# Modulation rows summed by one VectorE instruction of 1024 columns instead of four of 256

## The edit

`SEGS`, the number of pieces in which a row of 1024 columns is multiplied and summed, goes from 4 to 1. The partial sums in `part` shrink from four for each row to one, and the reduction in `take` runs over one element.

```diff
-        SEGS = 4
+        SEGS = 1
```

## The program it belongs to

```python
def adaln(cvec, w, b):
    mod = jax.nn.silu(cvec) @ w + b
    return jnp.split(mod, 6, axis=-1)
...
m_ctx = adaln(c_ctx, w_mod[l], b_mod[l])
m_lat = [m[:, None, :] for m in adaln(c, w_mod[l], b_mod[l])]
hp = modulate(rmsnorm(xp, norm1_g[l]), m_ctx[0], m_ctx[1])
...
xp = xp + m_ctx[2] * out_p
xs = xs + m_lat[2] * out_s
```

## The kernel as it stood

| | before |
|---|---|
| median of 3 runs | 3119.05 us (3117.54 to 3120.02) |
| profiled execution: own time, span | 3119.82 us, 3118.0 us |
| mean granted TensorE clock | 0.947 |
| PE busy | 2794.0 us (90%) |
| DVE busy | 1394.4 us (45%) |
| ACT busy | 832.1 us (27%) |
| POOL busy | 727.8 us (23%) |
| DVE L217, products into PSUM, x448 | 248.0 us, mean 616 ns |

### Its profile

One profiled execution on the slowest core, in us unless ns is written; L12 is line 12 of the kernel. 1 busy time (PEld: TensorE's weight loads), 2 busy tenths in 40 slices (PEclk: granted clock), 3 DMA queues, 4 the chain that ended last, 5 costly groups with the idle time before them and its releaser, 6 DMA issues. The chain is left out here.

```text
span 3118.0 us, 41354 instructions
## 1 busy us (share of the span) xinstructions
PE 2794.0 (90%) x16562; PEld 2658.8 (85%) x16562; DVE 1394.4 (45%) x2937; ACT 832.1 (27%) x1235; POOL 727.8 (23%) x279
## 2 busy tenths in 40 slices
PE   6994886969999999999589996889699999999995
PEld 4994775969999999999479995549699999999994
DVE  6996885672322222223445554543623222222235
ACT  4112665052111111111442222541521111111114
POOL 1551123142112211111231112332421122111110
PEclk9996998979999999999799997999899999999997
DMA  5433100412111111110223335304021111111101
GB/s 229 144 120 78 21 8 33 173 58 81 41 40 40 40 50 44 40 40 0 114 77 142 142 123 203 105 19 176 34 81 41 40 40 41 51 43 40 40 0 61
DMA packets 59395, 225.92 MB, mean 72 GB/s; under 512 B 7136, under 2 KB 20128, under 8 KB 49696
## 3 DMA queue, kind: packets, MB, share of 16 engines
q1 hardware_dynamic: 57712, 224.07, 20.3%
q10 hardware_dynamic: 1584, 0.51, 0.1%
HBM read 190.47 MB, written 29.88 MB: 71 GB/s over the span
## 5 line engine op out<-in xcount | busy, mean ns | idle before, releaser
L420 PE MATMUL ps<-hh,wi_hi 128*128 128x384 f32 x2112 | 710.3, 336 | 8.9 <-POOL hl L335 4.6
L421 PE MATMUL ps<-hl,wi_hi 128*128 128x384 f32 x2112 | 709.5, 336 | 0.0
L422 PE MATMUL ps<-hh,wi_lo 128*128 128x384 f32 x2112 | 709.4, 336 | 0.0
L802 DVE TENSOR_TENSOR hid<-ps,hid 128x384 f32<-128x384 f32 x132 | 73.4, 558 | 1048.6 <-ACT hid L712 1019.3
L420 PEld LDWEIGHTS ps<-hh,wi_hi 128*128 128x128 f32 x2112 | 399.0, 189 | 12.8 <-POOL hl L335 5.6
L421 PEld LDWEIGHTS ps<-hl,wi_hi 128*128 128x128 f32 x2112 | 399.4, 189 | 0.0
L422 PEld LDWEIGHTS ps<-hh,wi_lo 128*128 128x128 f32 x2112 | 399.2, 189 | 0.0
L712 ACT ACTIVATE hid<-ps 128x384 f32<-128x384 f32 x132 | 65.0, 493 | 1178.1 <-PE ps L422 1178.1
L792 DVE SCALAR_TENSOR_TENSOR x<-ps,mod,x 128x128 f32<-128x128 f32 (+1 forms) x704 | 327.3, 513 | 77.7 <-PE ps L422 72.9
L735 POOL TENSOR_TENSOR wi_lo<-raw_in,wi_hi 128x2048 fp32r<-128x2048 f32 x44 | 202.5, 4604 | 681.4 <-ACT wi_hi L703 681.4
L421 PE MATMUL ps<-hid_lo,wo_hi 128*128 128x384 f32 x1056 | 353.0, 334 | 0.0
(11 more groups left out here) (231 smaller groups left out, 3983.2 us busy)
## 6 DMA issues: line engine op xcount, KB each, us to landing
raw_in<-in_w_ffn_in_dram SPq DMA_DIRECT2D x44, 1024.0 KB, 4.7
wmt<-in_w_mod_t_dram SPq DMA_DIRECT2D x80, 512.0 KB, 3.6
raw_out<-in_w_ffn_out_dram SPq DMA_DIRECT2D x22, 1024.0 KB, 4.7
gla_spill<-turn SPq DMA_DIRECT2D x24, 576.0 KB, 2.8
raw<-in_w_in_odd_dram SPq DMA_DIRECT2D x24, 512.0 KB, 3.9
wm<-in_w_mod_dram SPq DMA_DIRECT2D x16, 512.0 KB, 11.3
raw<-in_w_in_even_dram SPq DMA_DIRECT2D x16, 512.0 KB, 4.4
x<-in_x_dram SPq DMA_DIRECT2D x4, 1152.0 KB, 9.6
```

The costliest lines, as they stand in the source:

```text
L420: pe.matmul(acc, w_hi, in_hi, start=first, stop=False)
L421: pe.matmul(acc, w_hi, in_lo, start=False, stop=False)
L422: return pe.matmul(acc, w_lo, in_hi, start=False, stop=last)
L802: dve.tensor_tensor(hid[:, t], ps[:, 2 * t + 1, 0:CW], hid[:, t], ALU.mult).then_inc(hid_done, 1)
```

## A guess before measuring

The prediction took the kernel to be bound by TensorE (90% busy), with most VectorE savings slack. Gains at the first stage's end and in attention's output projection gave 3119.05 - 3.7 - 1.4 = 3114.0 us, range 3111.5 to 3118.0.

## On the chip

Run time stayed within half a per cent, down by 0.23%.

| | before | after |
|---|---|---|
| median | 3116.96 us (12 runs, 3110.96 to 3120.39) | 3110.44 us (12 runs, 3102.42 to 3114.6) |
| ratio, 95% interval | | 0.9977 [0.9967, 0.9986] |
| DVE busy | 1394.4 us | 1294.6 us |
| POOL busy | 727.8 us | 747.2 us |
| DVE L217 into PSUM | x448, mean 616 ns | x112, mean 1574 ns |

The kernel is 6.5 us faster by the medians, 0.23% by the ratio.

The account below looks back on a forecast made before the run.

Parts of the forecast that it names:

- the end of the first stage: First place: VectorE's modulation ends after ScalarE's last eviction; brought about level, the stage ends with the eviction, 3.7 us gained.
- most of the work taken off VectorE is slack: Modulation stages: TensorE almost never waits for VectorE; of some 54 us saved over 160 rows, only two places count.
- the size of this term: End of the first stage: 3.7 us gained, at most 4.0, from eviction end 250.60 and TensorE's next start 254.97.
- a gate on the weights of the last 16 rows: Opening's last two pairs: weights arrive behind a gate set by the projection, so no more than 5.4 us less expected.
- The second place: Attention's output projection: second pair's weights wait behind four rows of VectorE; 0.34 us less each brings this forward 1.4 us.
- The cost of a row: VectorE modulation: one instruction plus one accumulator read, less overlap, about 1.33 us a row, 0.34 us less than now.
- The rival: Writing 1024 results across two PSUM banks at half rate, about 2.2 us: 3131 us; slower by over 0.2% given 0.06.
- The sum and its range: Whole kernel: 3119.05 - 3.7 - 1.4 = 3114.0 us, range 3111.5 to 3118.0.
- the 5.1 us of the forecast: Whole kernel: the two gains taken off the base, 3.7 us at the first stage's end and 1.4 in attention's output projection.
- The base of the sum: Whole kernel: the time before the change, 3119.05 us, from which the two gains were subtracted.
- Most of the chance: Whole kernel: within 0.2% 0.71, faster by over 0.2% 0.23, slower by over 0.2% 0.06.

## Looking back

### Why the prediction was wrong, and where it was right

**The main cause of the gain is the end of the first stage.** VectorE finished its modulation rows 4.1 us behind the last eviction (ScalarE's copy of the projection's last result out of PSUM) and held up the barrier of all engines; now it is done ahead of it. With one instruction per row in the opening stage alone the kernel took 3112.48 us against 3118.31 (ratio 0.9977 [0.9967, 0.9987]), as much as the whole change; with it in the three other stages alone it took 3118.18 us (0.9996 [0.9987, 1.0004]). The prediction named this place, and that most of the work taken off VectorE is slack: busy time fell by 99.8 us and the kernel by 6.5. With the new form in only the last two of the opening's eight pairs of weight tiles, 16 of the kernel's 160 rows, it took 3111.13 us.

**The step that failed is the size of this term: 3.7 us, at most 4.0, was forecast, and 5.0 measured.** It was read from one profile, in which VectorE ended 4.06 us and the barrier came 4.33 us behind the last eviction. In the three profiles with the opening's modulation work unchanged the barrier came 4.33, 5.69 and 5.82 us behind, 5.3 on average; with the whole change it came 0.26 and 0.27 us behind. The difference is 5.0 us; the first profile alone gives 4.1.

The prediction's reason for not expecting more was wrong too. It held that a gate on the weights of the last 16 rows would keep VectorE from gaining ahead of them, and that VectorE would end about level with the eviction. Before the change VectorE waited only 0.5 us for weights in the whole opening: it was behind with its own work, and hardly a gate held it. With all rows changed it ended 3.29 and 3.85 us ahead of the eviction, in spite of 45.9 us of waiting for weights in the first of the two profiles. This lead is worth nothing, as the stage then ends with the eviction.

**A second part of it was not thought of: the clock behind the barrier.** While TensorE waited 4.9 us across the barrier (6.25 us in a second profile with the opening unchanged), its granted clock fell from 2.4 to 1.2 GHz before attention began; with the change it falls 2.9 to 3.6 us after the barrier. From 40 to 50 us behind the barrier the mean granted clock was 0.50 in the two profiles with the long wait, and 0.69 to 0.73 in the four with the shorter one. Attention's first head took 53.1 and 52.9 us with the long wait, and 51.4 to 52.0 with the shorter one, 1.2 us less on average. Keeping TensorE busy with 28 unused matmuls until 1.5 us ahead of the late barrier, with all else as before, gave 51.9 us and a clock of 0.67 in that stretch; so it is the idle time that does this, as far as the one profile of that kernel shows. The Trainium skill's page TensorE: Matmul & The Clock Gate (What's actually happening) says that "the default state is throttled, and activity releases the throttle"; the traces agree: the clock fell during the 4.9 us of waiting, and stayed at 2.4 GHz up to the barrier where TensorE was kept busy. How the difference lasts over the some 30 us in which TensorE then stands idle in all these profiles is not shown. Nor is the wait at which it sets in: with a wait of 3.57 us, in a kernel with added VectorE work at the stage's end, the clock fell 0.3 us behind the barrier, and the first head still took 52.0 us.

**The second place was right in mechanism, and in size by the rows.** The weights of the second pair in the attention's output projection are queued behind loads that wait for four rows of VectorE. Forecast was 1.4 us; their issue moved 1.39 us closer to the first row. The gap of TensorE fell from 6.3 us (mean of four profiles with four instructions per row there) to 4.7 (mean of four with one), with scatter from the landing of the transfers (3.87 to 5.49). The stage, from its first matmul to the next stage's first GpSimd instruction, fell from 112.11 to 110.75 us in the same means, 1.4 us. The whole time does not show it: with the new form in the three other stages alone it moved by -0.1 us, with an interval of -4.1 to +1.2 us that holds 1.4 as well as none.

**The cost of a row was right.** 1.33 us was forecast for one instruction and its accumulator read; 1.32 us was measured. The rival, that a write across two PSUM banks would run at half the rate and end the kernel at 3131 us, did not occur: the instruction took 1.23 us.

**The sum and its range.** 5.0, 1.2 and 1.4 us make 7.6 us. The ratio's interval of the whole change, 4.4 to 10.3 us of 3117, holds that and the 5.1 us of the forecast, so the whole times alone do not tell the two apart; the terms are told from the rows. The medians moved 6.5 us. The base of the sum also lay high: 3119.05 us was the median of three runs, and twelve runs gave 3116.96, so 2.1 us of the 3.6 us between forecast and time come from there. The range allowed for neither, with single runs of one kernel 9 us apart. Most of the chance was put within 0.2%; the ratio is 0.23% with an interval from 0.14 to 0.33.

**What the first pair of profiles would have told wrongly.** They differ by 17.4 us, with attention 6.5 and GLA 5.1 us shorter. A second profile of the changed kernel had GLA back at 198.6 us (193.5 in the first, 198.6 before), and a kernel with the opening untouched had attention at 284.0 us (288.8 before, 282.3 and 284.1 after). GLA's 5 us were chance. In attention about 1 us belongs to the first head; the rest is not settled. It took 282.3 to 284.2 us in the four profiles with the new form in its output projection and 286.4 to 288.8 in the four without, and no run tells whether that is chance. A lasting 4 us there, with the 1.4 us of the projection, lies outside the interval of -4.1 to +1.2 us that the whole time has with only the three other stages changed, so at least part of it is scatter. Left open too: why the kernel with only the last two pairs changed came out 7.2 us faster, while its barrier still came 1.15 us behind the eviction; 4.1 us of tail and 1.2 us of clock make 5.3, at the edge of its interval (5.3 to 11.2 us of 3118).

### What to carry to other kernels

An off-path engine matters where a stage ends: look for the engine that reaches the barrier last, and count only what brings it level with the engine that ends next; here the shorter form in 16 rows of 160 did most of that. Take such a tail from several profiles, since it is a difference of two ends that scatter, and add what the matmul engine's idle time across the barrier does to its clock behind it. With one profile of each kernel, a stage whose code did not change but whose time did may be no more than scatter, to be checked by a second profile before it is explained.

### What the runs showed of the hardware

**Fewer, longer VectorE instructions slow GpSimd.** In the opening GpSimd's busy time rose from 88.7 to 104.7 us (76 to 250 us of each profile) for the same instructions. Groups of GpSimd in that stretch, after:

```profile
L1397 POOL TENSOR_TENSOR wlo<-raw,whi 128x1024 fp32r<-128x1024 f32 x12 | 35.8, 2982 | 62.3 <-ACT whi L1349 62.1
L1428 POOL TENSOR_TENSOR win<-win,edge 128x8 f32<-128x8 f32 x16 | 13.1, 817 | 1.3
```

The same two took 2531 and 307 ns before: each one about half a microsecond more, even those of 8 columns. The wait goes the other way too; the timeline after, with a GpSimd instruction that had begun before VectorE's:

```profile
235.47 4.04 POOL L1424 TENSOR_SCALAR win<-win 128x1169 f32<-128x1169 f32 x1
...
236.56 3.75 DVE L217 SCALAR_TENSOR_TENSOR ps<-wmt,silu_row 128x1024 f32<-128x1024 f32 x1
...
240.47 1.26 DVE L217 SCALAR_TENSOR_TENSOR ps<-wmt,silu_row 128x1024 f32<-128x1024 f32 x1
```

The VectorE instruction took 3.75 us, most of it beside that GpSimd instruction, and the next one of the same kind 1.26. The Trainium skill's page SBUF — State Buffer (Who interferes with whom) says that a VectorE instruction with two SBUF inputs contends with a GpSimd instruction that reads SBUF. The trace agrees, and shows that the price for GpSimd grows with the length of VectorE's instruction. Here GpSimd had time to spare.

**The sum along the row costs no rate, with two float32 inputs from SBUF.** 256 columns took 0.43 us and 1024 took 1.23, so 768 more columns cost 0.80 us, 1.04 ns each. The same operation without a sum, also with two float32 inputs from SBUF, took 1.22 us for 1024 columns; with one input from PSUM and one from SBUF it took 347 ns for 128 columns and 614 for 384 (means before), again 1.04 ns a column. The Trainium skill's page Vector Engine (DVE) Microarchitecture Reference (Points that are easy to get wrong) says that this instruction with two non-bf16 SBUF sources "halves throughput"; the measurement shows no halving against either of these, and it decides. No run here has bf16 inputs to compare with.
